# Preparing x in two column pieces, moving weight splits ahead of the head norms, and two matmuls a block in the convolution's first product

## What was changed

`x` comes as two inputs, `x_window` (the last 224 columns) and `x_past` (the first 288), each in two transfers of four chunks. The window is rounded, split, squared and summed by itself, and the first four tiles of `fox_qk` start from it; the past follows in the same way after weight tile 3 and before tile 4. The squares are taken four chunks at an instruction and added as a tree (4, 2, 1) rather than chunk by chunk, and `rstd` is made in two parts. The splits of weight tiles 1 to 5 are placed around x's preparation, later ones between the heads' outputs and their norms, and a head's norm comes one output later. Of the constants and vectors only the part needed early is loaded at the start, and GpSimd's loads wait until the past has landed. `conv_in` uses the two-matmul form; ScalarE copies the second half of each accumulator and VectorE adds it before multiplying by `rstd`.

```diff
         a2("bias_making", [P, 3 * P + 3 * P + B_HEADS + 3 * P])
+        x_sq, o = place("x_sq", [P, KC, CTX], F32, area2 + 4 * (3 * 3 * P + B_HEADS))
+        assert o + 4 * KC * CTX <= area2 + AREA
         fv = a2("fv", [P, TB, FOX_W])
...
-            x_f = A["x_f"].rearrange("(c p) n -> p c n", p=P)
             load_tiles(0, 1)
-            sp.dma_start(vec[:], A["vectors"]).then_inc(vec_in, 16)
-
-            for c in range(KC):
-                sp.dma_start(h[:, c, :], x_f[:, c, :]).then_inc(x_in[c], 16)
+            small = VCOL["conv_taps"]
+            sp.dma_start(vec[:, 0:small], A["vectors"][:, 0:small]).then_inc(vec_in, 16)
+            for i in range(2):
+                cs = slice(4 * i, 4 * i + 4)
+                sp.dma_start(h[:, cs, W0:CTX], A["x_window"][:, cs, :]).then_inc(window_in[i], 16)
             load_tiles(1, 2)
-            sp.dma_start(cst[:], A["shape_cst"]).then_inc(cst_in, 16)
-            load_tiles(2, TILE0["mem_k"])
+            early = 3 * P
+            sp.dma_start(cst[:, 0:early], A["shape_cst"][:, 0:early]).then_inc(cst_in, 16)
+            load_tiles(2, 4)
+            for i in range(2):
+                cs = slice(4 * i, 4 * i + 4)
+                sp.dma_start(h[:, cs, 0:W0], A["x_past"][:, cs, :]).then_inc(past_in[i], 16)
+            load_tiles(4, 6)
+            sp.dma_start(cst[:, early:], A["shape_cst"][:, early:]).then_inc(cst_rest_in, 16)
+            load_tiles(6, TILE0["mem_k"])
             sp.wait_ge(operand_lo, OP0["gla"] + 4)
+            sp.dma_start(vec[:, small:], A["vectors"][:, small:]).then_inc(taps_in, 16)
             sp.dma_start(mem_f[:], A["mem_f"].rearrange("(c p) n -> p c n", p=P)).then_inc(mem_in, 16)
...
+            def x_stat(step, c0, n):
+
+                pe.wait_ge(x_summed, step)
+                return mm(ps[:, 6, c0:n], c_("ones1024"), ssum[:, c0:n], start=True, stop=True)
+
             def fox_between(j):
-                if j == 2:
+                if j == 0:
                     pe.wait_ge(cst_in, 16)
-                    stat("x", n=CTX, tokens=TB)
-                for s in {3: (0, 1), 4: (2, 3)}.get(j, (j - 1,) if j > 4 else ()):
+                    x_stat(3, W0, CTX).then_inc(stat_ready, 1)
+                if j == 3:
+                    pe.wait_ge(operand_lo, OP0["x"] + 2 * KC)
+                if j == 4:
+                    pe.wait_ge(rstd_ready, 1)
+                    pe.wait_ge(x_summed, 6)
+                    for b in range(TB):
+                        mm(ps[:, 7, b:b + 1], ssum[:, b * P:(b + 1) * P], c_("ones1024", 1), start=True, stop=True)
+                    x_stat(6, 0, W0).then_inc(stat_ready, 1)
+                for s in {4: (0, 1), 5: (2, 3), 6: (4,), 7: (5, 6)}.get(j, ()):
                     norm_stat(s, "head64", [s], fox_columns(s)[1])
             outputs("fox_qk", a_hi, a_lo, fox_columns, ready=OP0["x"], between=fox_between)
             norm_stat(7, "head64", [7], CTX)
             outputs("gates", a_hi, a_lo, (0, CTX))
+            pe.wait_ge(cst_rest_in, 16)
...
             outputs("conv_in", a_hi, a_lo, (0, WIN), ready=OP0["conv"], after_first=lambda: stat("conv"),
-                    between=conv_between)
+                    between=conv_between, both=window_both)
             replicate(KC - 1)
...
-            def stat_rstd(n=WIN, tokens=0, bank=6, to=rstd, rows=P, power=-0.5):
+            def stat_rstd(n=WIN, tokens=0, bank=6, to=rstd, rows=P, power=-0.5, c0=0):
                 stats[0] += 1
                 act.wait_ge(stat_ready, stats[0])
                 if tokens:
                     ln_exp(rstd_tok[0:rows, 0:tokens], ps[0:rows, 7, 0:tokens], rstd_ready, rows=rows)
-                ln_exp(to[:, 0:n], ps[:, bank, 0:n], rstd_ready, power=power)
+                ln_exp(to[:, c0:n], ps[:, bank, c0:n], rstd_ready, power=power)
...
             act.wait_ge(vec_ready, 1)
-            for c in range(KC):
-                act.wait_ge(x_in[c], 16)
-                A_(a_hi[:, c, :], h[:, c, :], ACT.Copy, scale=v_("norm_mix_g", c)).then_inc(operand_hi, 1)
-            for c in range(KC):
-                if c % 4 == 0:
-                    split_hi(1 + c // 4)
-                chunk_square(h[:, c, :], CTX)
-            act.wait_ge(cst_in, 16)
-            A_(ident_r[:], ident, ACT.Copy).then_inc(consts_ready, 1)
-            A_(causal_r[:], c_("causal"), ACT.Copy).then_inc(consts_ready, 1)
+
+            def x_hi(chunks, c0, n, landed):
+                for c in chunks:
+                    if c % 4 == 0:
+                        act.wait_ge(landed[c // 4], 16)
+                    A_(a_hi[:, c, c0:n], h[:, c, c0:n], ACT.Copy, scale=v_("norm_mix_g", c)).then_inc(operand_hi, 1)
+
+            def x_squares(c0, n):
+                for i in range(2):
+                    A_(x_sq[:, 4 * i:4 * i + 4, c0:n], h[:, 4 * i:4 * i + 4, c0:n], ACT.Square).then_inc(x_square, 1)
+
+            x_hi(range(KC), W0, CTX, window_in)
+            split_hi(1)
+            x_squares(W0, CTX)
+            split_hi(2)
+            split_hi(3)
+            stat_rstd(n=CTX, c0=W0)
+            x_hi(range(KC), 0, W0, past_in)
+            split_hi(4)
+            x_squares(0, W0)
...
                 for j in range(8):
-                    split_hi(t0 + j + HI_AHEAD)
-                    if j == 0 and name == "fox_qk":
-                        stat_rstd(n=CTX, tokens=TB)
+                    if name != "fox_qk":
+                        split_hi(t0 + j + HI_AHEAD)
+                    if j == 3 and name == "fox_qk":
+                        stat_rstd(n=W0, tokens=TB)
                     if j == 0 and name == "mem_k":
...
                     if per == 1:
-                        if j >= 1:
-                            norm_of(j - 1)
-                if per == 2:
-                    norm_of(2)
+                        if j <= 5:
+                            split_hi(t0 + j + 5)
+                        if j >= 2:
+                            norm_of(j - 2)
+                norm_of(8 // per - 2)
                 norm_of(8 // per - 1)
...
+            act.wait_ge(cst_rest_in, 16)
+            A_(ident_r[:], ident, ACT.Copy).then_inc(consts_ready, 1)
+            A_(causal_r[:], c_("causal"), ACT.Copy).then_inc(consts_ready, 1)
             act.wait_ge(sel_in, 16)
...
             for m in range(KC):
-                split_hi(TILE0["conv_in"] + 2 * m + HI_AHEAD)
-                split_hi(TILE0["conv_in"] + 2 * m + 1 + HI_AHEAD)
+                for i in range(2):
+                    split_hi(TILE0["conv_in"] + 2 * m + i + HI_AHEAD)
+                    second_half("conv_in", 2 * m + i, 2 * m + i + 1, i, WIN)
                 act.wait_ge(acc_read, OUT0["conv_in"] + 2 * m + 2)
...
             dma = nc.gpsimd.dma_start
+
+            pool.wait_ge(past_in[1], 16)
             dma(rel[:], A["rel_bias_2"]).then_inc(hot_in, 16)
...
             split_lo(0)
-            for c in range(KC):
-                chunk_lo(a_lo[:, c, :], a_hi[:, c, :], h[:, c, :], v_("norm_mix_g", c), OP0["x"] + c)
-            for c in range(KC):
-                if c % 4 == 0:
-                    split_lo(1 + c // 4)
-                add_square(CTX, fresh=c == 0)
+
+            def x_lo(first, c0, n):
+                for c in range(KC):
+                    chunk_lo(a_lo[:, c, c0:n], a_hi[:, c, c0:n], h[:, c, c0:n], v_("norm_mix_g", c), OP0["x"] + first + c)
+
+            def x_sums(first, c0, n):
+
+                dve.wait_ge(x_square, first // 3 * 2 + 2)
+                for i, left in enumerate((4, 2, 1)):
+                    if i:
+                        dve.wait_ge(x_summed, first + i)
+                    to = x_sq[:, 0:left, c0:n] if left > 1 else ssum[:, c0:n].unsqueeze(1)
+                    V.tensor_tensor(to, x_sq[:, 0:left, c0:n], x_sq[:, left:2 * left, c0:n], ALU.add).then_inc(x_summed, 1)
+
+            x_lo(0, W0, CTX)
+            split_lo(1)
+            x_sums(0, W0, CTX)
+            split_lo(2)
+            split_lo(3)
...
                 for j in range(8):
-                    if name == "x_q" or j >= 2:
+                    if name == "fox_qk":
+                        if j % 4 == 0:
+                            wait_rstd(1 + j // 4)
+                    elif name == "x_q" or j >= 2:
                         split_lo(t0 + j + AHEAD)
...
                     V.tensor_tensor(dst(j), source, by[:, c0:c0 + n], ALU.mult).then_inc(acc_read, 1)
-                    if per == 1:
-                        if j >= 1:
-                            norm(s0 + j - 1)
-                if per == 2:
-                    norm(s0 + 2)
+                    if name == "fox_qk":
+                        if j == 1:
+                            x_lo(KC, 0, W0)
+                            split_lo(4)
+                            x_sums(3, 0, W0)
+                            split_lo(5)
+                        if 2 <= j <= 5:
+                            split_lo(t0 + j + 4)
+                        if j >= 2:
+                            norm(s0 + j - 2)
```

(31 more changed lines are left out.)

## The computation

```python
def first_block(x, mem, ...):
    h = x
    h = h + parallel_mixer(rms_norm(h, norm_mix_g), w_in, ...)
    h = h + memory_cross_attention(...)
    u = jax.nn.relu(rms_norm(h, norm_mlp_g) @ mlp_w1)
    return h + (u * u) @ mlp_w2

def parallel_mixer(xn, w_in, ...):
    proj = xn @ w_in
    fq, fk, fv, ff, gq, gk, gv, glr, gr = jnp.split(proj, _split_points(), axis=-1)
    fq = rms_norm(fq.reshape(B, S, FOX_HEADS, FOX_HEAD_DIM), fox_q_norm_g)
    fk = rms_norm(fk.reshape(B, S, FOX_HEADS, FOX_HEAD_DIM), fox_k_norm_g)
    ...

def conformer_conv(x, w_pw1, b_pw1, w_dw, b_dw, ln_g, ln_b, w_pw2, b_pw2):
    a = jax.nn.glu(x @ w_pw1 + b_pw1, axis=-1)
    y = lax.conv_general_dilated(a, w_dw, ...) + b_dw
    return jax.nn.silu(layernorm(y, ln_g, ln_b)) @ w_pw2 + b_pw2

def second_block(x, ...):
    h = h + conformer_conv(rmsnorm(h, norm_mix[0]), ...)
    h = h + swiglu_ffn(...)
    h = h + banded_sink_attention(...) @ w_o
    h = h + swiglu_ffn(...)
    return rmsnorm(h, norm_final)
```

## Where the time went without the edit

| | |
|---|---|
| time, median of 3 runs | 917.91 us (916.78 to 918.44) |
| the profiled execution's own time | 921.17 us |
| span of its slowest core (core 4) | 919.2 us |
| spans of the eight cores | 910.7 to 919.2 us |
| PE busy | 859.6 us (94%) |
| DVE busy | 555.0 us (60%) |
| ACT busy | 443.2 us (48%) |
| mean granted TensorE clock of core 4 | 0.954 |

### One profiled run, no edit

The page is one execution under the profiler, slowest core; times in us unless marked ns, Lnnn a source line. Parts: engine busy times, 40 slices in busy tenths (PEclk is TensorE's granted clock), DMA queues, the critical chain, the costliest instruction groups (busy, mean ns, idle before and its releaser), DMA issues. The chain is left out here.

```text
span 919.2 us, 14646 instructions; the slowest of 8 cores (910.7 to 919.2 us)
## 1 busy us (share of the span) xinstructions
PE 859.6 (94%) x5842; PEld 730.2 (79%) x5842; DVE 555.0 (60%) x987; ACT 443.2 (48%) x816; POOL 10.6 (1%) x17
## 2 busy tenths in 40 slices
PE   3899999989899989999999999977999999988996
PEld 2777777879788879999999988877999999933332
DVE  3546555648666668998888744277777776541001
ACT  4553333437554536654556643375666665332220
POOL 2000010000000000000000000000000000000000
PEclk9999999968999999999999999987999999977998
DMA  8523811315255325666666552208997776697994
GB/s 238 197 92 120 144 47 36 107 43 179 96 207 183 115 65 188 207 218 201 208 215 214 182 162 94 71 4 281 340 314 240 221 251 229 208 316 271 329 330 160
DMA packets 48579, 168.22 MB, mean 183 GB/s; under 512 B 6352, under 2 KB 7584, under 8 KB 48512
## 3 DMA queue, kind: packets, MB, share of 16 engines
q1 hardware_dynamic: 47456, 163.93, 54.7%
q0 software_dynamic: 1056, 3.36, 2.5%
HBM read 165.43 MB, written 1.84 MB: 182 GB/s over the span
## 5 line engine op out<-in xcount | busy, mean ns | idle before, releaser
L1668 DVE TENSOR_TENSOR w_lo<-raw,w_hi 128x1024 fp32r<-128x1024 f32 x177 | 214.7, 1219 | 24.1 <-ACT w_hi L1238 22.3
L1238 ACT ACTIVATE w_hi<-raw 128x1024 fp32r<-128x1024 f32 x177 | 184.6, 1049 | 66.6 <-PE ps L759 33.3
L698 PE MATMUL ps<-h_x,w_hi 128*128 128x448 f32 (+1 forms) x624 | 199.0, 382 | 5.5 <-DVE h_x L2097 4.0
L700 PE MATMUL ps<-h_x,w_lo 128*128 128x224 f32 (+1 forms) x624 | 165.3, 265 | 0.0
L698 PEld LDWEIGHTS ps<-h_x,w_hi 128*128 128x128 f32 x624 | 120.6, 193 | 14.4 <-issue 4.0
L700 PEld LDWEIGHTS ps<-h_x,w_lo 128*128 128x128 f32 x624 | 122.8, 197 | 0.0
L698 PE MATMUL ps<-mid_x,w_hi 128*128 128x384 f32 x352 | 105.6, 372 | 2.2 <-DVE mid_x L2114 2.2
L690 PE MATMUL ps<-a_x,w_hi 128*128 128x224 f32 (+1 forms) x264 | 87.0, 329 | 20.2 <-DVE a_x L1701 15.4
L698 PE MATMUL ps<-a_x,w_hi 128*128 128x448 f32 x320 | 101.2, 376 | 0.0
L700 PE MATMUL ps<-mid_x,w_lo 128*128 128x192 f32 x352 | 89.6, 255 | 0.0
L700 PE MATMUL ps<-a_x,w_lo 128*128 128x224 f32 x320 | 84.2, 263 | 0.0
(11 more groups left out here) (311 smaller groups left out, 1316.6 us busy)
## 6 DMA issues: line engine op xcount, KB each, us to landing
raw<-in_weights SPq DMA_DIRECT2D x195, 512.0 KB, 4.5
raw_more<-in_weights SPq DMA_DIRECT2D x55, 512.0 KB, 8.0
raw_last<-in_weights SPq DMA_DIRECT2D x30, 512.0 KB, 13.7
raw_token<-in_weights SPq DMA_DIRECT2D x16, 512.0 KB, 13.7
raw_hidden<-in_weights SPq DMA_DIRECT2D x9, 512.0 KB, 9.6
h<-in_x_f SPq DMA_DIRECT2D x8, 256.0 KB, 10.2
band_bias<-bias_rows POOLq DMA_DIRECT2D x1, 1536.0 KB, 18.2
mem_f<-in_mem_f SPq DMA_DIRECT2D x1, 1024.0 KB, 7.2
```

The source lines that it names most:

```text
L698: mm(ps[:, o % 4, 0:2 * n].rearrange("p (a n) -> p a n", a=2), w_hi[:, t % RING, s], both(k), start=first, stop=False, skip_group_check=True)
L700: return mm(ps[:, o % 4, 0:n], w_lo[:, t % RING, s], x_hi[:, k, c0:c0 + n], start=False, stop=last, skip_group_check=True)
L1238: A_(w_hi[:, t % RING, :], raw_tile(t), ACT.Copy).then_inc(w_hi_ready, 1)
L1668: V.tensor_tensor(w_lo[:, t % RING, :], raw_tile(t), f32(w_hi[:, t % RING, :]), ALU.subtract)\
```

## On the chip

New time over old: 0.9921, so faster.

The changed kernel took 911.06 us (median of 4 runs, 908.51 to 912.41) against 918.17 us (916.78 to 919.03) for the kernel before: ratio 0.9921, 95% interval 0.9895 to 0.9947. It is 7.1 us faster. 905 us was forecast with a range of 899.5 to 910.5, so the direction was right and the size was not. The profiled execution took 908.51 us; its cores span 896.7 to 906.7 us.

A forecast was written before the change was run, and what follows sets the result against it. It took TensorE as starved in the first 40 us and full in the convolution's first product. From 917.9 us it subtracted 11 for the start and 2 for the convolution: 904.9, predicted as 905 us, range 899.5 to 910.5.

The forecast's parts named there:

- tile 1 at about 18 us: Start of the kernel: weight tile 1 starts at about 18 us, still 5 us earlier than 23.50.
- the fifth tile at about 29, 11 us earlier: Start of the kernel: tile 4, first over all 512 columns, starts at about 29 us instead of 39.88.
- The wait for the window's sum of squares: Before tile 1: TensorE waits for this sum, after rounding, one weight split, two squares and three additions; no separate size.
- from there every stage follows TensorE, so it should reach the end: From tile 4's start onward: the 11 us gained there should remain through to the kernel's end.
- The clock behind the start: After tile 4's start: the sum 917.9 - 11 - 2 has no term for the clock.
- The convolution's 2 us: Convolution's first product: a block goes from 0.33 us to 0.31 to 0.32; over 128 blocks, 2 us.
- The prediction's fear: Start: past, tiles 4 and 5 land late; tile 4 gains nothing, loses 5 us; about 921 us; slower: 0.03.
- 11 us for the start: Start of the kernel: tile 4's earlier start takes 11 us off the path.

## Afterwards

### Why the prediction was right on the direction and wrong on the size

**Main cause.** The kernel is 7.1 us faster (911.06 us against 918.17) because TensorE no longer starves while x is prepared: its fifth weight tile, the first over all 512 columns, starts at 27.4 us instead of 38.9 (medians of eight cores). With x's preparation changed and the convolution's product left as before, the ratio to the kernel before was 0.9917, with the whole change 0.9922 on the same chip. With the convolution's product changed alone the slowest core took as long as before (916.3 us in both, means over undisturbed runs). Which part of x's preparation brings it (the smaller first load, the new order of the splits, the squares added as a tree, the loads put off) no run separates.

**The start, step by step, came out as forecast.** The prediction put tile 1 at about 18 us and the fifth tile at about 29, 11 us earlier; core 2 has them at 17.78 and 28.73, and the median gain is 11.5 us. The wait for the window's sum of squares that it named is there too, 1.53 us.

**The step that failed is "from there every stage follows TensorE, so it should reach the end".** The gain was read at one tile's start as if the same work lay behind it in both kernels. It does not. In the kernel before, the eight token sums, the sum over 512 columns and the first two heads' norms were done ahead of the fifth tile, partly while TensorE was waiting anyway. Afterwards the token sums, the past's sum and those norms stand behind it: the fifth tile's work ends at 34.19 us and the sixth starts at 36.16, 2.0 us. The later norms add a wait of 1.25 us for ScalarE at 57.5 us, where the kernel before waits 0.58. Together 2.7 us, and that is what the traces show: from the fifth tile's start to the first write of fv (the first attention's values) all 22 undisturbed cores with the new preparation take 58.1 to 58.2 us, and those with the old one take 55.5 where the clock stays high. In the other direction, 8 of the 14 undisturbed cores with the old preparation had a low-clock stretch near 38 us, with which seven of them take 56.9 or 57.0 us and one 58.4, and it is gone. Averaged over cores the gain is 11.1 us at the fifth tile and 9.4 at fv. At the end x's preparation alone leaves 8.1 us on the average core, where 11 were forecast.

**The clock behind the start was put at nothing.** Near 137 us, at the end of the first attention, TensorE waits 0.85 us for a scaled output and then has little to do; the granted clock over 135 to 140 us is 0.54, so for most of it the lower of the two levels, 1.2 GHz. 19 of 22 cores with the new preparation have this stretch and 6 of 14 with the old one (there, near 145 us); each of those 14 had either it or the one near 38 us, never both. It costs 3.2 us (65.4 against 62.2 us from the first write of f_o, the first attention's output, to that of state, the linear attention's). Averaged over cores, x's preparation loses 1.4 us of its gain on this way, from 9.9 to 8.5. With nine matmuls put there whose results nobody reads it was gone on all eight cores and the changed kernel took 906.29 us; with the same place held up idly for 1.3 us more it was longer on all eight, 10.2 us instead of 6.8. The Trainium skill, "TensorE: Matmul & The Clock Gate", section "What's actually happening", says that the throttled state is the default and that activity releases it; these two runs agree. But this does not explain the missing gain by itself: the same nine matmuls shortened the kernel before by 2.6 us on the average core, as much as the changed one (2.4). In the kernel before 2.0 us of them come right behind this place, where a longer stretch near 190 us shrank from 20.5 to 23.9 us on seven of eight cores to 17.1 on all eight.

**The convolution's 2 us were right in the stage and smaller at the end.** The stage is 1.7 us shorter, by 0.33 to 0.31 us a block. Right behind it, where TensorE is idle for the layer norm, the low clock lasts 10.2 us instead of 6.8 on 32 of 38 cores, and the next stages take 1.5 us longer on average (194.1 against 192.6). By that path 0.2 us would be left. The spans say more: the average core of the undisturbed runs was 1.5 us faster with this form alone and 1.3 us faster with it on top of x's preparation, while the slowest core kept nothing in either. How much of it survives stays open.

**The time is that of the slowest core.** The prediction added up one core's path. The cores of one execution lie apart, by how early the start is done (the fifth tile starts at 25.9 to 28.7 us on the eight cores of the changed kernel) and by which stretches of low clock each meets; the slowest was 3.3 us above the mean before and 5.4 after (3.5 with the unused matmuls in either kernel), which takes 2.1 us off the average core's 9.4. Why the spread grew isn't shown: it was 3.7 with x's preparation alone (three runs) and 4.9 with the convolution's form alone (four), and each of these means has a standard error of 0.3 to 0.7 us.

**The account.** Forecast were 11 us for the start and 2 for the convolution, 13. On the average core the start measured 8.1 and the convolution's form on top of it 1.3, together 9.4. Less 2.1 of spread: 7.3 on the slowest. Of the start's gain of 11.1 us at the fifth tile 3.0 are missing at the end. 2.7 are the work and the wait moved behind that tile, less 1.0 for the low-clock stretch that is gone near 38 us; 1.4 go between f_o and state, where the stretch near 137 us is. The small rest (0.5 us won between fv and f_o, 0.4 lost behind state) is within the noise of 0.5 to 0.8 us. The prediction's fear, that the past and the next tiles would land as late as before, did not come true; on core 2 the past's four-chunk transfers had landed by 19.73 us, when GpSimd's first load starts.

### What to carry to other kernels

When a starved start is repaired, read the gain at a point behind which both versions have the same work left, not at the first instruction that moved. Count low-clock stretches at the places where TensorE waits for a short chain of small operations, even a wait under a microsecond: work moved or saved ahead of such a place changes whether the stretch falls there. If the time is that of the slowest of several cores, add the spread between cores to the range, since it varied by 2 us between kernels that differ little on the average core.

### What the runs showed of the hardware that was not expected

- Nine matmuls whose results nobody reads, at a place with 0.85 us of idle time, made a kernel of 911 us faster by 4 us (ratio 0.9875 against 0.9922), although they cost 1.1 us themselves where they stand.
- The same program on eight cores met different low-clock stretches in one execution: 65.4 us or 62.2 us for the same instructions. The stretch near 137 us goes with more lost time behind it: on the 19 cores of the new preparation that had it the one near 190 us lasted 20.5 us and the way from state to the last split of `mem` 49.5; on the three that had not, 17.1 and 46.2. The Trainium skill, "TensorE: Matmul & The Clock Gate", section "What's actually happening", says that one kernel can show different numbers of slow matmuls from run to run; here it is so from core to core.
- A shorter, equally dense product (TensorE busy for 65.0 of the 65 us from 520 to 585 us with either form) ahead of an idle place was followed by a longer low-clock stretch (10.2 against 6.8 us). Why was not tried.
